# Weight-panel splits placed behind the row maximum in block 1's attentions, and between the latents of layer 1's latent attention

## The diff under test

Three moves, with no operation added or removed. In both latent attentions VectorE's `step(p0 + 5)` stands behind the maximum and the output of item 3 * per + 1 rather than before its maximum (per is the number of items of one head, 4 in layer 0 and 2 in layer 1). In both neighbourhood attentions the splits of VectorE and of ScalarE stand at the end of an item rather than at its start: VectorE's behind the maximum, the copy of modulation rows and the output, ScalarE's behind the exponential and the copy of the turned probabilities. In layer 1's latent attention ScalarE rounds panel p0 + 5, the one with the keys' and values' weights, ahead of the second latent's rounding and squares rather than behind them. GpSimd's order is as it was.

```diff
@@ ScalarE, layer 1's latents
                     square_latent(*LATENTS[0])
+                    step(p0 + 3)
                     hi_latent(*LATENTS[1])
                     square_latent(*LATENTS[1])
-                    step(p0 + 3)
                     std_latent("kv", KVR, 0, 1.0)
@@ ScalarE, neighbourhood attention
-                    for j in splits_at(l, n):
-                        step(p0 + j)
                     if n >= per and n % per == 4 % per and n // per - (per == 4) >= 1:
                         turned(n // per - (per == 4) - 1)
...
-                attend(tg, items, na_hook)
+                attend(tg, items, na_hook, lambda n: [step(p0 + j) for j in splits_at(l, n)])
@@ VectorE, latent attention
                 def hook(n):
                     if n % per == 1 and n // per + 1 < HEADS:
                         heads(n // per + 1)
-                        if n // per + 1 == 4:
-                            step(p0 + 5)
...
                 def after(n):
 
+                    if n == 3 * per + 1:
+                        step(p0 + 5)
                     if l == 0 and mod_in_mla(n) is not None:
                         mod_vectors(mod_in_mla(n))
@@ VectorE, neighbourhood attention
                 def after(n):
 
+                    for j in splits_at(l, n):
+                        step(p0 + j)
                     for m, i in plan[n]:
                         if i is None:
                             mod_vectors(m)
...
-                    for j in splits_at(l, n):
-                        step(p0 + j)
```

## What the kernel has to compute

```python
def mla_attend(q_nope, q_rope, k_nope, k_rope, v):
    s = (jnp.einsum('bhqd,bhkd->bhqk', q_nope, k_nope)
         + jnp.einsum('bhqr,bkr->bhqk', q_rope, k_rope)).astype(jnp.float32) * MLA_SCALE
    p = jax.nn.softmax(s, axis=-1).astype(v.dtype)
    return jnp.einsum('bhqk,bhkd->bhqd', p, v)

def mla_keys(a, kv_norm_w, w_kv_up):
    _, kv_down, k_rope = split_cols(a, A_SPLITS)
    kv = to_heads(rms_norm(kv_down, kv_norm_w) @ w_kv_up, MLA_HEADS)
    return kv[..., :MLA_NOPE], k_rope, kv[..., MLA_NOPE:]

# hybrid_layer, 8 heads in the latent (MLA) and in the neighbourhood (NA) attention
z = modulate(rms_norm(h, norm1_w), sh1, sc1) @ w_in          # mod: silu(c) @ w_mod + b_mod
ya, ya_c = mla_mixer(a, a_c, ...)
yb, yb_c = gla_mixer(bb, bb_c, ...)
yc, yc_c = na_mixer(cc, cc_c, ...)      # 8 x 16 window with a bias table, and all context keys
h = h + g1 * merge_branches(ya, yb, yc, gates, ...)
h = h + g2 * swiglu(modulate(rms_norm(h, norm2_w), sh2, sc2), w_ffn_in, w_ffn_out)
```

## Where the time went without the edit

| | before |
|---|---|
| median of three runs | 2924.64 us |
| profiled execution, its own time | 2929.86 us |
| its span in the profile | 2928.1 us |
| mean granted TensorE clock | 0.979 |
| TensorE busy | 2793.3 us, 95% |
| VectorE busy | 1503.6 us, 51% |
| ScalarE busy | 1357.1 us, 46% |
| GpSimd busy | 1030.1 us, 35% |
| DMA, mean over the span | 143 GB/s |

### Profiler output for the unedited kernel

One profiled execution on the slowest core, in us unless ns is written; L12 is line 12 of the kernel. 1 busy time (PEld: TensorE's weight loads), 2 busy tenths in 40 slices (PEclk: granted clock), 3 DMA queues, 4 the chain that ended last, 5 costly groups with the idle time before them and its releaser, 6 DMA issues. The chain is left out here.

```text
span 2928.1 us, 53445 instructions
## 1 busy us (share of the span) xinstructions
PE 2793.3 (95%) x20917; PEld 2512.5 (86%) x20917; DVE 1503.6 (51%) x2555; ACT 1357.1 (46%) x2096; POOL 1030.1 (35%) x521
## 2 busy tenths in 40 slices
PE   7999999999999999999999999999889999988998
PEld 5667677788899999776889999999779999977998
DVE  4453543433633534555445745745657475466644
ACT  3321233433444545432355543655556565555555
POOL 0102020122355454111315355345525444543344
PEclk9999999999999999999999999999999999999999
DMA  6562343233466566311426665565326656632563
GB/s 223 173 212 93 116 131 94 69 97 107 130 194 186 175 192 178 94 46 44 98 65 179 185 196 175 173 196 154 111 73 187 191 169 189 185 116 62 155 196 106
DMA packets 574921, 418.26 MB, mean 143 GB/s; under 512 B 36695, under 2 KB 552477, under 8 KB 574749
## 3 DMA queue, kind: packets, MB, share of 16 engines
q1 hardware_dynamic: 574748, 415.88, 48.3%
HBM read 414.78 MB, written 2.88 MB: 143 GB/s over the span
## 5 line engine op out<-in xcount | busy, mean ns | idle before, releaser
L607 POOL TENSOR_TENSOR wlo<-raw,whi 128x768 fp32r<-128x768 f32 (+2 forms) x313 | 850.4, 2720 | 1489.9 <-ACT whi L583 1488.5
L646 PE MATMUL psum<-xh_n,whi 128*128 128x256 f32 (+3 forms) x2400 | 691.6, 288 | 19.0 <-DVE rtmp L3253 8.9
L607 DVE TENSOR_TENSOR wlo<-raw,whi 128x1280 fp32r<-128x1280 f32 (+2 forms) x313 | 476.5, 1523 | 441.1 <-ACT whi L583 440.3
L648 PE MATMUL psum<-xh_n,wlo 128*128 128x256 f32 (+3 forms) x2400 | 680.3, 283 | 0.0
L647 PE MATMUL psum<-xl_n,whi 128*128 128x256 f32 (+3 forms) x2400 | 680.2, 283 | 0.0
L583 ACT ACTIVATE whi<-raw 128x2048 fp32r<-128x2048 f32 (+2 forms) x313 | 565.7, 1809 | 213.6 <-PE psum L648 80.4
L646 PEld LDWEIGHTS psum<-xh_n,whi 128*128 128x128 f32 (+2 forms) x2400 | 456.2, 190 | 40.6 <-issue 21.8
L648 PEld LDWEIGHTS psum<-xh_n,wlo 128*128 128x128 f32 (+2 forms) x2400 | 457.7, 191 | 3.2
L647 PEld LDWEIGHTS psum<-xl_n,whi 128*128 128x128 f32 (+2 forms) x2400 | 454.8, 189 | 3.0
L1112 PE MATMUL psum<-hidh,whi 128*128 128x256 f32 x1232 | 345.3, 280 | 2.1 <-DVE hidl L2795 1.6
L1113 PE MATMUL psum<-hidl,whi 128*128 128x256 f32 x1232 | 344.1, 279 | 0.0
(11 more groups left out here) (394 smaller groups left out, 5479.8 us busy)
## 6 DMA issues: line engine op xcount, KB each, us to landing
raw<-in_ffn_w_in SPq DMA_DIRECT2D x176, 512.0 KB
raw<-in_w_in SPq DMA_DIRECT2D x136, 512.0 KB
raw<-in_w_ffn_in SPq DMA_DIRECT2D x132, 512.0 KB
raw<-in_w_mod SPq DMA_DIRECT2D x96, 512.0 KB
raw<-in_ffn_w_out SPq DMA_DIRECT2D x88, 512.0 KB
raw<-in_w_ffn_out SPq DMA_DIRECT2D x66, 512.0 KB
raw<-in_w_out SPq DMA_DIRECT2D x40, 512.0 KB
raw<-in_w_a_o SPq DMA_DIRECT2D x16, 256.0 KB
```

The lines of the kernel that those rows point to most:

```text
L607: eng.tensor_tensor(wlo[slot][:, c0:c1], raw[raw_at[p0] % 3][:, c0:c1], whi[slot][:, c0:c1].bitcast(F32), ALU.subtract).then_inc(sem_, 1)
L646: pe.matmul(dst, sh, mh, start=start and n == 0, stop=False, skip_group_check=True)
L648: last = pe.matmul(dst, sl, mh, start=False, stop=n == len(pairs) - 1, skip_group_check=True)
```

## On the chip

Change in run time: -0.33%.

| | before | after |
|---|---|---|
| median over all runs of this comparison | 2930.57 us (20 runs) | 2921.37 us (20 runs) |
| ratio after to before, 95% interval | | 0.9967 (0.9952 to 0.9982) |
| profiled execution, its own time | 2929.86 us | 2927.38 us |
| its span in the profile | 2928.1 us | 2925.6 us |
| mean granted TensorE clock | 0.979 | 0.975 |

The kernel became 0.33% faster, some 9.7 us (0.0033 of 2930 us). Single executions of one kernel spread over more than that (2909.1 to 2932.4 us for the changed one; one of the kernel before took 8635.77 us, which is in the median and not in the ratio), and the two profiled executions differ by 2.5 us only.

What follows compares the result with a forecast made beforehand. TensorE, 95% busy, was taken as the bound. Waits of 3 + 1.5 + 1 + 1.2 = 6.7 us, plus 2.5 us for the clock, less 1 us, gave 8 us: 2924.6 to 2916.5 us, range 2909 to 2926 us.

Steps and rivals of the forecast that it cites:

- TensorE bounds the kernel and the change can win only its waits and the slow clock behind them: Whole kernel: TensorE is 95% busy, so the gain is at most its single waits and the slow clock behind them.
- Layer 0's neighbourhood attention: 3 us off: Layer 0's neighbourhood attention: maximum and modulation rows done before anyone waits for the transfer; 3 us off TensorE's 3.49 us idle.
- 1 us for waits that come up again: Whole kernel: 1 us taken away from the forecast gain for waits that come up again later.
- Layer 0's latent attention: 1.5 us off: Layer 0's latent attention: TensorE's 2.76 us wait for probabilities behind VectorE's low part shrinks by 1.5 us; GpSimd's share stays.
- Layer 1's latent attention and latents: 1 us and 1.2 us off: Layer 1: 1 us off the 1.98 us probabilities wait; in the latents 1.84 us goes, sums 0.6 us later, 1.2 us off.
- 2.5 us for the low clock: Behind each wait the clock is low for some microseconds; 2.5 us of gain added for that, an estimate.
- The way to the other side: Neighbourhood attentions: TensorE meets VectorE's late-panel wait an item later, once per split; 2 us gained elsewhere eaten up, ending at 2928 us.

## Looking back

### Why the prediction came out close, and which of its steps did not hold

The changed kernel was forecast at 8 us or 0.3% faster, within 0.5%, and measured 0.33% faster (0.9967, 0.9952 to 0.9982). The main cause is one that the forecast's sum did not have: VectorE's low-part split stands behind the maximum in the neighbourhood attentions, so in layer 1 two heads' score products start together again. With the neighbourhood attentions' moves alone the ratio was 0.9971 (0.9945 to 0.9997), nearly all of the gain, and layer 1's stage went from 82.1 to 76.6 us in it; it is 76.6 us in all five traces that have VectorE's move and keep the pairs. The latent attentions' moves alone gave 0.9995 (0.9966 to 1.0024): they win about as much in layer 1 (67.0 to 61.4 us with them alone), but layer 0's gives it back. The two intervals overlap, so it is the stretches that tell these parts apart, not the ratios.

- *TensorE bounds the kernel and the change can win only its waits and the slow clock behind them.* The second half of this step failed, and with it the sum, which had no term for layer 1's neighbourhood attention. TensorE's waits on others in layer 1's neighbourhood attention (1440 to 1520 us) were 2.9 us in all, and 5.5 us were won there (of which 0.7 us by the clock). A 64-row product that starts alone takes 1.12 us, and two that start together take 1.13 us. Before, four of the stage's eight pairs had come apart and took 3.06, 2.81, 1.45 and 2.02 us; with VectorE's splits behind the maximum they took 1.13 us each, 4.8 us less in all. Two of the four showed no wait at all. Taking the pairs of both layers apart in the changed kernel, with no product and no wait added, made it some 21 us slower (1.0040 against 0.9967). The Trainium skill, "TensorE: Matmul & The Clock Gate", section "Packing small matmuls — row/col tiling", says that products whose weights lie in different row groups of the array run at the same time. By that rule, the traces agree: four passes in 1.13 us, two in 1.12 us.
- *Layer 0's neighbourhood attention: 3 us off, as TensorE's 3.49 us wait behind a late panel goes.* The wait went, for the reason given: the modulation rows are now copied ahead of the split. But 2.72 us came back two items later, behind the next split, a key copy and a maximum; TensorE's waits for modulation rows fell from 5.3 to 4.2 us in all, and the whole stage, clock included, by 2.1 us (154.8 to 152.7 us). The prediction took only 1 us for waits that come up again, in the whole kernel. Moving that last split alone did not remove it: two items later it caused a wait of 3.49 us, and the kernel was at 0.9987.
- *Layer 0's latent attention: 1.5 us off.* Its waits fell from 2.76 to 1.24 + 0.83 us, 0.7 us off, as the maximum came earlier but the modulation rows later. And the clock then stayed low for 13.7 us rather than 3.4 us: the piece from 150 to 175 us took 29.2 us rather than 24.9. With this one move undone the changed kernel took 0.9938 of the time before. So the term had the wrong sign, in four of the five traces that have the move; in the fifth the low clock lasted 3.4 us and the piece took 24.5 us.
- *Layer 1's latent attention and latents: 1 us and 1.2 us off.* Both held and came out somewhat larger: 1.98 to 0.46 us, and 1.84 us gone for 0.41 us at the sums (forecast 0.6).
- *2.5 us for the low clock.* In layer 1's latents and latent attention alone the time at the low clock fell from 14.1 to 6.7 us, worth about 3.7 us at half rate, and that stretch from 67.0 to 60.7 us. In layer 0 (150 to 405 us) it rose from 34.7 to 43.9 us. The two nearly cancel, and over the whole of the two profiled executions the low clock rose, from 123.7 to 144.7 us. So no gain of this term shows in the total. The Trainium skill, "TensorE: Matmul & The Clock Gate", section "What's actually happening", has the clock either at full or at half rate, 2.4 or 1.2 GHz. The trace agrees: all its records are 1.0 or 0.5, and 512-column matmuls start 0.23 us apart at the one and 0.43 us at the other.
- *The way to the other side: VectorE waits for a late panel ahead of the next maximum, and TensorE meets that wait an item later.* Such a wait came once, in layer 0 (2.72 us), but for another reason: the panels of both splits there had landed, and what TensorE met was VectorE's own work, a split of 1.49 us with a key copy and a maximum behind it. In layer 1 it did not come.

So the close total is luck, a sum of misses: 5.5 us not foreseen, about as much given back in layer 0 between 150 and 405 us (255.2 to 261.0 us), and only layer 1's latents near their forecast. That ScalarE's splits in the neighbourhood attentions moved too made no gain: with them put back the ratio was 0.9963.

What stays open: why the clock stays low so long after the move in layer 0's latent attention, and whether it always does; the low clock behind layer 0's neighbourhood attention varies as much, from 13.7 to 37.9 us in the stretch from 405 to 560 us, and no move goes with it. And layer 0's merge and feed-forward part (560 to 1203 us) took 642.3 to 642.9 us in four traces and 646.7 to 650.5 us in the four that had the neighbourhood attentions' moves otherwise untouched or with ScalarE's put back, while the stretch from 1512 to 2000 us took 477.2 and 478.0 us in two traces and 485.6 to 488.6 us in the six others. Each kernel has one trace, so it is not known whether this goes with the kernel or with the execution. It is as large as the measured gain, so how the 9.7 us divide among the stretches is shown for the stages the change acts in and not for the whole.

### What to carry to other kernels

A wait in front of one half of a pair of small products costs the wait and the pairing: look in the timeline for groups that are sometimes x4 and sometimes twice x2 at the same duration, or x4 with a longer one, for no list of waits shows the difference. In a queue shared by an attention's statistics and a background conversion, put the conversion behind the statistic that TensorE's next products hang on, and read from the trace which engine's queue it is, since in layer 1's neighbourhood attention only VectorE's move did anything. Price a shortened wait with its clock on both sides: a stretch can lose waiting time and come out longer.

### What the runs showed of the hardware that was not expected

The duration of a 64-row score product is 1.12 us alone and 1.13 us for two of them in different halves of the rows. The clock was low for 13.7 us in a row while TensorE was busy for all of the 16 us around them (159 to 175 us of the changed kernel, granted 0.57). And the 256-column matmuls of a feed-forward loop run at one of two spacings, with the clock granted in full in both and no wait between them. The timelines show it in layer 0's loop, before and after:

```profile
1100.04 0.28 PE L1112 MATMUL psum<-hidh,whi 128*128 128x256 f32 x1
1100.15 0.28 PE L1113 MATMUL psum<-hidl,whi 128*128 128x256 f32 x1
1100.26 0.28 PE L1114 MATMUL psum<-hidh,wlo 128*128 128x256 f32 x1
```

```profile
1105.97 0.28 PE L1112 MATMUL psum<-hidh,whi 128*128 128x256 f32 x1
1106.09 0.28 PE L1113 MATMUL psum<-hidl,whi 128*128 128x256 f32 x1
1106.20 0.28 PE L1114 MATMUL psum<-hidh,wlo 128*128 128x256 f32 x1
```

The medians over 40 us are 0.113 us and 0.118 us, 4% apart, for hundreds of microseconds: 5.6 us lost between 1000 and 1200 us, 9.0 us won between 1600 and 2000 us, in parts of the program that the change does not touch. The spacing changes within one execution too: in the kernel before it is 0.118 us up to about 980 us, 0.113 us from about 1010 to 1150 us and 0.118 us behind. How much of the spread of single executions it makes is not shown. It is a reason to judge a change of this size by stretches, and by those that the change touches.
